# One-hot matmuls in place of the last scatter of a mixture-of-experts block

**Profile.** One profiled execution on the slowest core, in us unless ns is written; L12 is line 12 of the kernel. 1 busy time (PEld: TensorE's weight loads), 2 busy tenths in 40 slices (PEclk: granted clock), 3 DMA queues, 4 the chain that ended last, 5 costly groups with the idle time before them and its releaser, 6 DMA issues.

```text
span 1847.7 us, 20960 instructions
## 1 busy us (share of the span) xinstructions
PE 1662.7 (90%) x6926; PEld 1229.6 (67%) x6926; DVE 1382.8 (75%) x1197; ACT 1048.9 (57%) x1037; POOL 298.3 (16%) x281
## 2 busy tenths in 40 slices
PE   1799999988899469999999999999999999999871
PEld 1677678876577446767777767777767777777640
DVE  5678754766545757898898898889889889888626
ACT  2246831456622324677677677668667767766511
POOL 0400000100000010321323223132132222312100
PEclk9899999999999579999999999999999999999985
DMA  8434136221125557999999999999999999999535
GB/s 317 134 137 134 42 133 217 85 87 51 46 84 221 206 207 293 395 416 389 391 420 392 381 413 394 384 402 402 378 388 415 381 377 413 385 376 400 194 144 230
DMA packets 113856, 519.83 MB, mean 281 GB/s; under 512 B 17554, under 2 KB 50674, under 8 KB 59506
## 3 DMA queue, kind: packets, MB, share of 16 engines
q1 hardware_dynamic: 98970, 491.34, 67.9%
q0 software_dynamic: 9568, 17.23, 2.7%
q10 hardware_dynamic: 5272, 10.67, 1.6%
HBM read 514.46 MB, written 19.66 MB: 289 GB/s over the span
## 4 chain that ended last, share of the span: by engine, by line
PE 62%; DVE 16%; issue 9%; ACT 8%; DMA 3%; SPq 1%; POOL 0%; DVEq 0%; POOLq 0%; ACTq 0%
PE ps L2080 28%; PE ps L2096 13%; PE ps L1812 9%; DVE lo L1664 7%; PE ps L1997 2%; PE ps L2012 2%; PE ps L2052 2%; ACT hi L1082 2%; ACT hi L850 1%; PE ps L2067 1%; DMA xt<-x_dram 1%; PE ps L1879 1%; PE ps L1926 1%; PE ps L2060 1%; DVE gmin L1697 1%
## 5 line engine op out<-in xcount | busy, mean ns | idle before, releaser
L1664 DVE TENSOR_TENSOR lo<-raw,hi 128x2048 fp32r<-128x2048 f32 x318 | 716.8, 2286 | 156.3 <-ACT hi L1082 156.3
L1082 ACT ACTIVATE hi<-raw 128x2048 fp32r<-128x2048 f32 x318 | 596.8, 1911 | 231.1 <-PE ps L2080 216.9
L1812 PE MATMUL ps<-hT,hi 128*128 128x512 f32 x720 | 237.5, 404 | 16.7 <-DVE qbd L1423 8.2
L2080 PE MATMUL ps<-hi,x_a 128*128 128x512 f32 x864 | 242.6, 410 | 0.0
L2080 PEld LDWEIGHTS ps<-hi,x_a 128*128 128x128 f32 x864 | 162.3, 191 | 41.8 <-issue 9.4
L747 POOL TENSOR_TENSOR ticks<-eps 128x1 f32<-128x1 f32 x100 | 69.2, 692 | 744.7 <-ACT ysb L1119 721.9
L1812 PEld LDWEIGHTS ps<-hT,hi 128*128 128x128 f32 x720 | 136.8, 190 | 54.4 <-issue 15.7
L1812 PE MATMUL ps<-hT,lo 128*128 128x512 f32 x360 | 141.4, 393 | 0.0
L2080 PE MATMUL ps<-hi,x_b 128*128 128x512 f32 x480 | 137.0, 407 | 4.0 <-DVE lo L1664 2.8
L2096 PE MATMUL ps<-raw,a 128*128 128x512 f32 x288 | 129.4, 592 | 0.0
L2080 PE MATMUL ps<-raw,x 128*128 128x512 f32 x288 | 129.4, 592 | 0.0
(11 more groups left out here) (326 smaller groups left out, 2486.4 us busy)
## 6 DMA issues: line engine op xcount, KB each, us to landing
raw<-w_e_dram SPq DMA_DIRECT2D x396, 1024.0 KB, 8.8
raw<-w_ada_dram SPq DMA_DIRECT2D x24, 1024.0 KB, 6.9
raw<-w_in_dram SPq DMA_DIRECT2D x15, 1024.0 KB, 5.7
raw<-w_merge_gate_dram SPq DMA_DIRECT2D x8, 1024.0 KB, 5.2
yk<-yk_d SPq DMA_DIRECT2D x4, 2048.0 KB, 14.4
raw<-w_branch_rnn_dram SPq DMA_DIRECT2D x8, 640.0 KB, 4.4
raw<-w_branch_attn_dram SPq DMA_DIRECT2D x4, 1024.0 KB, 4.8
raw<-w_out_dram SPq DMA_DIRECT2D x4, 1024.0 KB, 4.8
```

Source lines behind the costliest of these rows:

```text
L1082: s.activation(hi[u.slot(i)][:, :], raw[i][:, :], ACT.Copy).then_inc(hi_done, 1)
L1664: v.tensor_tensor(lo[i][:, :], raw[i][:, :], hi[u.slot(i)][:, :].bitcast(F32), ALU.subtract).then_inc(split_done, 1)
L1812: last = mm(ps[:, bank, :], wk[:, k, c0:c0 + P], acts[xa][:, k0 + k, :], start=start and k == 0 and q == 0, stop=stop and k == kn - 1 and ...
L2080: last = mm(ps[:, q, :], x_, w[:, q * 512:(q + 1) * 512], start=False, stop=i == M1 - 1, skip_group_check=True)
```

**Timings so far.**

| | us |
|---|---|
| median of three runs | 1852.51 (1850.18 to 1853.71) |
| the profiled execution | 1849.45 |
| its span | 1847.7 |

**Task.**

```python
yrows = lax.map(expert_block, (xrows, block_e)).reshape(rows, D)   # (silu-like GLU) @ w_e2[e] + b_e2[e]
y = jnp.einsum('tkd,tk->td', yrows[dest_by_assign], top_w)         # weighted sum of a token's 4 rows
...
x = x + gate_f * _rmsnorm(y, g_post_ffn[l])
```

**Modification.** The last block (number n_over + 31) is not scattered. Early in the expert loop GpSimd writes zeros to the places of its rows in `yk_d`, with the same indices. The read back waits for all other scatters alone, into slots that the last down projection doesn't use. VectorE sums the read rows, and then adds the last block's rows, which TensorE brings to their tokens by a one-hot matrix (`pick_s`) times `ysb`. The bias matmuls stand around the last down projection, the transpose of the dense weights ahead of it; the dense weights are worked out before the expert loop; ScalarE, not VectorE, copies `wdT`.

```diff
+BIAS_AT, LAST_AT = (0, 2, 6, 0), (4, 2, 6, 0)
...
-            for i in range(2):
-                sp.dma_start(x2t[i][:, :, :], ...).then_inc(x2t_in, 16)
+            sp.wait_ge(chunk_used, At(LAST, n_over)(MS, W_MIX - MS + 2 * M1))
             sp.dma_start(be2[:, :], a["b_e2"][0]).then_inc(be2_in, 16)
+            sp.wait_ge(xT_done, n_over + (NE + 1))
+            sp.wait_ge(xg_in, n_over * 16 + 16 * (NE + 2))
+            sp.dma_start(x2t[:, :, :], x2_d.rearrange("(i p) d -> p i d", p=P)).then_inc(x2t_in, 16)
...
             sp.wait_ge(y_out, n_over * 16 + 16 * NE)
             for i in range(TT):
-                sp.dma_start(yk[:, i, :, :], yk_rows[i]).then_inc(yk_in[i], 16)
+                sp.dma_start(yk[i][:, :, :], yk_rows[i]).then_inc(yk_in[i], 16)
...
+            g.memset(zero_y[:, :], 0.0).then_inc(xg_zero, 1)
+            g.tensor_copy(idx_now[:, 2:3], asg_i[:, bass.DynSlice(n_over + LAST, 1)]).then_inc(idx_done, 1)
...
+            pool.indirect_dma_start(out=yk_d[:, :], out_offset=bass.IndirectOffsetOnAxis(ap=idx_now[:, 2:3].bitcast(U32), axis=0),
+                                    in_=zero_y[:, :], in_offset=None, bounds_check=SEQ * TOPK - 1, oob_is_err=False).then_inc(y_out, 16)
...
-            b = At(NE, n_over)
-            scatter(b, 1, CAP_A, b(2, 1))
...
             u = finish(n_over)
+            hi_w(u, u.chunks[0])
+            act.wait_ge(wdT_ps, 1)
+            s.activation(wdT[:, :], ps[0:NE, 0, :], ACT.Copy).then_inc(wdT_done, 1)
             hi_a(u.b, "A")
-            hi_w(u, *u.chunks)
+            hi_w(u, *u.chunks[1:])
...
+            for i in range(TT):
+                ins = v.tensor_scalar(pick_s[:, i, :], iota_f[:, :], last_t[:, 1 + i:2 + i], None, ALU.is_equal)
+            ins.then_inc(pick_done, 1)
...
+            def add_last(i):
+                c_ = yk[i][:, 0, :]
+                dve.wait_ge(last_ps, i + 1)
+                last = ps[:, LAST_AT[i]:LAST_AT[i] + 2, :].rearrange("p b n -> p (b n)")
+                v.scalar_tensor_tensor(out=c_, in0=last, scalar=last_w[:, i:i + 1], in1=c_, op0=ALU.mult, op1=ALU.add).then_inc(comb_done, 1)
...
             def finish(i):
-                c_ = comb[:, i, :]
+                dve.wait_ge(comb_done, i + 1)
+                tl.link(v.tensor_tensor(yk[i][:, 1, :], yk[i][:, 0, :], gate_f[:, :], ALU.mult))
                 dve.wait_ge(t_ssq, 2 * i + 2)
                 tl.link(v.reciprocal(ssq[:, 1, i:i + 1], ssq[:, 1, i:i + 1]))
-                tl.link(v.scalar_tensor_tensor(out=c_, in0=c_, scalar=ssq[:, 1, i:i + 1], in1=gate_f[:, :], op0=ALU.mult, op1=ALU.mult))
-                v.tensor_tensor(c_, c_, x2t[i // 2][:, i % 2, :], ALU.add).then_inc(fin_done, 1)
-
-            combine(0)
-            dve.wait_ge(x2t_in, 32)
+                v.scalar_tensor_tensor(out=yk[i][:, 2, :], in0=yk[i][:, 1, :], scalar=ssq[:, 1, i:i + 1], in1=x2t[:, i, :],
+                                       op0=ALU.mult, op1=ALU.add).then_inc(fin_done, 1)
+
+            for i in range(TT):
+                combine(i)
+            add_last(0)
+            dve.wait_ge(x2t_in, 16)
             for i in range(TT):
                 if i + 1 < TT:
-                    combine(i + 1)
+                    add_last(i + 1)
                 finish(i)
...
+            def last_rows(i):
+                for h in range(2):
+                    last = mm(ps[:, LAST_AT[i] + h, :], pick_s[:, i, :], ysb[:, h * 512:(h + 1) * 512], start=True, stop=True)
+                last.then_inc(last_ps, 1)
...
+            down_bias(0)
+            turn_a(b)
+            down_bias(1)
+            turn_down(u)
+            down_bias(2)
+            pe.wait_ge(yb_read, 1)
+            down_bias(3)
+            pe.wait_ge(pick_done, 1)
+            pe.wait_ge(y_done, b(1, 0))
+            last_rows(0)
+            for i in range(1, TT):
+                pe.wait_ge(yb_read, i + 1)
+                last_rows(i)
```

More of the change, by code:

```diff
@@ L305, in hybrid_block @@
         asgv = keep("asgv", [P, TOPK, TT])
-        idx_now = keep("idx_now", [P, 2], I32)
+        idx_now = keep("idx_now", [P, 3], I32)
+        last_w = keep("last_w", [P, TT])
+        last_t = keep("last_t", [P, 1 + TT])
         gate_m = keep("gate_m", [P, D])
@@ L397, in hybrid_block @@
         low = z("low", [P, 4, 512], F32R, 118)
-        yk = z("yk", [P, TT, TOPK, D], F32, 0)
-        comb = z("comb", [P, TT, D], F32, 64)
+        yk = [z(f"yk{i}", [P, TOPK, D], F32, 16 * i) if i < 2 else put(f"yk{i}", [P, TOPK, D], F32, slots_at + 16 * KB * (i - 2)) for i in range(TT)]
         tjunk = z("tjunk", [P, D], F32, 80)
[L402 to L406, removed]
+        wdense = z("wdense", [P, TT, NE], F32, 128)
+        wtmp = z("wtmp", [P, TOPK, TT, NE], F32, 114)
+        wdT = z("wdT", [NE, SEQ], F32, 106)
+        pick_s = z("pick_s", [P, TT, P], F32, 108)
+        x2t = z("x2t", [P, TT, D], F32, 64)
+        be2 = z("be2", [NE, DE], F32, 110)
+        zero_y = z("zero_y", [P, D], F32, 106)
         ps = ctx.enter_context(nc.psum_tensor("ps", [P, 8, 512], F32))
@@ L544, in hybrid_block @@
         yb_ps = sem("yb_ps")
+        yb_read = sem("yb_read")
+        pick_done = sem("pick_done")
+        last_ps = sem("last_ps")
         comb_done = sem("comb_done")
@@ L683, in _ @@
             load_down(At(LAST, n_over))
-            for i in range(2):
-                sp.dma_start(x2t[i][:, :, :], x2_d[i * 2 * P:(i + 1) * 2 * P, :].rearrange("(i p) d -> p i d", p=P)).then_inc(x2t_in, 16)
+            sp.wait_ge(chunk_used, At(LAST, n_over)(MS, W_MIX - MS + 2 * M1))
             sp.dma_start(be2[:, :], a["b_e2"][0]).then_inc(be2_in, 16)
+            sp.wait_ge(xT_done, n_over + (NE + 1))
+            sp.wait_ge(xg_in, n_over * 16 + 16 * (NE + 2))
+            sp.dma_start(x2t[:, :, :], x2_d.rearrange("(i p) d -> p i d", p=P)).then_inc(x2t_in, 16)
             yk_rows = yk_d.rearrange("(i p k) d -> i p k d", p=P, k=TOPK)
@@ L691, in _ @@
             for i in range(TT):
-                sp.dma_start(yk[:, i, :, :], yk_rows[i]).then_inc(yk_in[i], 16)
+                sp.dma_start(yk[i][:, :, :], yk_rows[i]).then_inc(yk_in[i], 16)
             for i in range(TT):
                 sp.wait_ge(fin_done, i + 1)
-                sp.dma_start(out_tok[i], comb[:, i, :]).then_inc(out_done, 16)
+                sp.dma_start(out_tok[i], yk[i][:, 2, :]).then_inc(out_done, 16)
             sp.wait_ge(out_done, 16 * TT)
@@ L777, in freed @@
             def freed(b, back):
-                pool.wait_ge(y_out, b(16, 16 - 16 * back))
+                pool.wait_ge(y_out, b(16, 32 - 16 * back))
                 tick(2).then_inc(ysb_free, 1)
@@ L793, in _ @@
             gather(At(1), 2, 3)
+            pool.wait_ge(order_done, 1)
+            n_over = pool.value_load(order_i[0:1, OVER_AT:OVER_AT + 1], min_val=0, max_val=N_OVER)
+            g.memset(zero_y[:, :], 0.0).then_inc(xg_zero, 1)
+            g.tensor_copy(idx_now[:, 2:3], asg_i[:, bass.DynSlice(n_over + LAST, 1)]).then_inc(idx_done, 1)
+            pool.wait_ge(xg_zero, 2)
+            pool.wait_ge(idx_done, 4)
+            tick(3)
+            pool.indirect_dma_start(out=yk_d[:, :], out_offset=bass.IndirectOffsetOnAxis(ap=idx_now[:, 2:3].bitcast(U32), axis=0),
+                                    in_=zero_y[:, :], in_offset=None, bounds_check=SEQ * TOPK - 1, oob_is_err=False).then_inc(y_out, 16)
             def iteration(b, cap):
-                scatter(b, 2, cap, b(2, 0))
-                gather(b, 2, b(2, 1))
+                scatter(b, 2, cap, b(2, 1))
+                gather(b, 2, b(2, 2))
                 freed(b, 2)
@@ L805, in _ @@
             iteration(b, CAP_A)
-            scatter(b, 1, CAP_B, b(2, 2))
+            scatter(b, 1, CAP_B, b(2, 3))
             freed(b, 1)
-            n_over = pool.value_load(order_i[0:1, OVER_AT:OVER_AT + 1], min_val=0, max_val=N_OVER)
             with pool.Fori(0, N_OVER) as t:
@@ L811, in _ @@
                     b = At(NE, t)
-                    gather(b, 2, b(2, 1))
-                    scatter(b, 1, CAP_A, b(2, 2))
+                    gather(b, 2, b(2, 2))
+                    scatter(b, 1, CAP_A, b(2, 3))
                     freed(b, 1)
-            b = At(NE, n_over)
-            scatter(b, 1, CAP_A, b(2, 1))
         @block.scalar
@@ L1193, in _ @@
                 act.wait_ge(comb_done, i + 1)
-                s.activation(tjunk[:, :], comb[:, i, :], ACT.Square, accum_out=ssq[:, 0, i:i + 1]).then_inc(t_ssq, 1)
+                s.activation(tjunk[:, :], yk[i][:, 0, :], ACT.Square, accum_out=ssq[:, 0, i:i + 1]).then_inc(t_ssq, 1)
                 act.wait_ge(t_ssq, 2 * i + 1)
@@ L1653, in _ @@
             link(v.tensor_tensor(topw[:, :, :], topw[:, :, :], ssq[:, 0, :].unsqueeze(2).to_broadcast([P, TT, TOPK]), ALU.mult))
+            for k in range(TOPK):
+                ins = v.tensor_tensor(wtmp[:, k, :, :], oh[:, TT * k:TT * k + TT, :], topw[:, :, k:k + 1].to_broadcast([P, TT, NE]), ALU.mult)
+            link(ins)
```

(41 more changed lines are left out.)

**Effect.** New time over old: 0.9967, so close to no change.

| | before | after |
|---|---|---|
| median of seven runs, us | 1850.18 (1846.65 to 1853.71) | 1843.70 (1841.89 to 1845.12) |
| ratio, 95% interval | | 0.9967 (0.9956 to 0.9978) |
| span of the profiled execution, us | 1847.7 | 1840.1 |
| TensorE / VectorE / ScalarE / GpSimd busy, us | 1662.7 / 1382.8 / 1048.9 / 298.3 | 1676.9 / 1388.2 / 1049.4 / 295.5 |

The kernel became faster by 0.33%, 6.5 us between the medians (4.1 to 8.1 by the interval); the forecast was 1841.8 us, 10.7 us under the 1852.5 of three runs.

A forecast was written before the change was run, and what follows sets the result against it. The prediction took the kernel as bound by a chain, not throughput: last down projection, scatter, read back, sums. First sum 1797 + 37 + 3 gave a span near 1837 instead of 1847.7; predicted 1841.8 us, range 1837.5 to 1846.5.

The forecast's parts named there:

- the read back starts before the last down projection instead of behind it and its scatter: Tail: with the last block out of the memory round trip, the read back needs only the scatter before it, landed at 1782.16.
- The first piece: First of the four 2 MB pieces of rows read back; forecast to land near 1790, so VectorE can sum while TensorE works.
- Where VectorE's first sum starts: Tail on VectorE: first sum at about 1797, behind the split of the last activations, put 4 to 5 us later than 1786.06.
- a tile of bias at 2.3 us: Ahead of the transposes: the split waits for the bias of one tile, 9.11/4 = 2.3 us, and for a ScalarE copy.
- VectorE's added work: VectorE's tail of 31.3 us gains the last rows' multiply, about 1.3 us per tile, 5.5 us with shifts in the finish.
- The sums of the dense weights, moved far ahead: Far ahead of the tail: the weights' sums fall into idle time of VectorE there.
- The step that failed: Tail: down projection ends near 1806; the third sum, at about 1807.5, hardly waits for its bias.
- The stated slower end: Read back lands no earlier, held behind last weights and other loads on its queue; longer tail alone shows, 1858 us; slower 0.03.

**Why the prediction was right in the main, and 3 us too low in the trace.**

The kernel became 6.5 us faster by the medians (ratio 0.9967, interval 0.9956 to 0.9978) and 7.6 us by the spans of the profiles; the forecast was 10.7 us. The forecast time of 1841.8 us was 1.9 us below the measured 1843.70; the other 2.3 us of the gain that is missing come from the kernel before, which had been put at 1852.51 from three runs and has its median at 1850.18 in seven. Below, the tail is the stretch from ScalarE's copy of the last but one block's rows (the copy) to the end of the span.

**The main cause of the gain: the read back starts before the last down projection instead of behind it and its scatter.** This was forecast, and it was shown: with that one start put back behind the down projection and the 2 us of one tile's bias, and all else of the change kept, the tail grew by 18.6 us and the kernel took 1861.62 us, 1.0052 of the kernel before. Without the early start the rest of the rearrangement is a loss. The first piece was forecast to land near 1790; issued at 1783.25, it landed 7.9 us later.

**Where VectorE's first sum starts: right, in part by luck.** The forecast put it near 1797 us, with 4 to 5 us of delay of the split of the last activations that runs ahead of it on VectorE; it started at 1796.23, and the split ran 4.9 us later than before (1790.98 against 1786.06; 4.2 counted from the copy). The one term of that delay that had a price, a tile of bias at 2.3 us, took 3.77 us, so that the whole came out is partly luck. With the transposes put ahead of the bias, the delay was gone: the split started 12.6 us after the copy, against 13.5 in the kernel before.

**VectorE's added work: right.** It was put at 5.5 us, on top of the 31.3 us before; the four operations that add the last rows take 1.28 us each, 5.1 us, and from the first sum to the end of its last operation VectorE took 40.8 us with its wait of 3.76, so 37.1 without, against 37 in the forecast.

**The sums of the dense weights, moved far ahead: no cost that shows, as forecast.** They run at 674.6 to 676.5 us. The 0.7 us by which the changed kernel comes later to the tail is older than they are: at 666.85 us it starts the matmuls that the kernel before starts at 666.21, as its clock rose later just ahead of them (granted clock 0.50 against 1.00 from 664 to 665 us).

**The step that failed: "The down projection, ready for its copy at 1801.16 before, then ends near 1806, and the third sum, at about 1807.5, hardly waits for its bias".** The third sum is that of the third of four tiles. The down projection ended near 1808.4, VectorE waited 3.76 us for the third tile's bias behind it, and the third sum started at 1810.5, 3.0 us late. From there to the end it is 29.6 us, and 1807.5 + 29.6 = 1837.1 is the forecast span, so this one step holds the 3 us by which the span missed (1840.1 against 1837): the wait of 3.76 us, less the 0.8 us by which the first sum came early. (Counted from the copy the miss is 2.4 us, as this execution came 0.7 us later to it.) With the third bias left out, VectorE did not wait, and the tail became 3.7 us shorter.

What was mis-sized in it is the bias ahead of the down projection. The forecast charged one tile at 2.3 us, the mean of four tiles in the kernel before. Two tiles stand there, around the transposes, at 3.77 and 3.78 us, since TensorE ran at its lower clock level (granted clock 0.50). The down projection, too, took 14.9 us instead of 14.0, as the clock rose 5.1 us into it and not 3.3. With both tiles of bias left out, the down projection started 5.1 us sooner and the tail was 5.7 us shorter. With the transposes alone moved ahead of them, the first sum came 5.3 us earlier, but the tail followed the down projection and lost only 2.4 us. The early sums, then, are no longer what sets the end; TensorE's order is.

The stated slower end, a read back held behind the weights on its queue, didn't come: the read back was issued at 1783.25, and VectorE waited for no piece of it. Its price, 5.7 us over the kernel before, fits the run with the read back held until behind the down projection and a tile of bias: its tail was 10.4 us longer than before, and 4.5 us of that are a read back that started later, counted from the copy, than in the kernel before.

The medians show 1.1 us less gain than the spans; the two kernels spread over 7.1 and 3.2 us between runs, so nothing is made of that difference.

**What to carry to other kernels.**

When a round trip through memory moves off the chain, look at what the waiting engine needs next and where its producer now stands: here three of four sums could run early, and the end was set by the one operand that was left behind the long matmul group. Small matmuls put ahead of a long group delay the whole group, and their price is that of the clock level where they will run (3.77 us a tile of bias here), not the mean of where they ran before (2.3 us). A last partial result can be applied by a one-hot matmul from SBUF while all other rows are already summed, and this pays only if the read back really starts early: with a late one the kernel was 0.5% slower than before.

**What the runs showed of the hardware.**

**TensorE stayed at its lower clock level through nearly 14 us of unbroken work.** Views of engine busy time by stretch (bounds in us and length, then busy us of each engine with the count of instructions, granted TensorE clock as a share of full speed, DMA share, GB/s). The changed kernel, from the first bias on, and then late in the down projection:

```profile
1784.00:1798.00 14.00, 13.86 (x27) 7.49 (x28) 7.74 (x12) 2.96 (x4) 0.00 (x0) 0.50 1.00 414
1799.00:1808.00 9.00, 9.00 (x28) 4.91 (x26) 7.57 (x6) 0.00 (x0) 0.00 (x0) 1.00 0.61 259
```

The kernel before, from the start of its down projection, ahead of which TensorE was idle for 7.4 us:

```profile
1787.00:1790.00 3.00, 3.00 (x7) 2.42 (x8) 2.97 (x6) 0.00 (x0) 0.34 (x1) 0.50 0.00 0
1791.00:1801.00 10.00, 10.00 (x32) 5.50 (x31) 0.00 (x0) 0.00 (x0) 0.00 (x0) 1.00 0.00 0
```

And the kernel without the two early tiles of bias, whose down projection starts at 1789.23:

```profile
1789.00:1793.00 4.00, 3.77 (x9) 3.00 (x10) 2.83 (x7) 1.08 (x1) 0.00 (x0) 0.50 0.96 410
1793.00:1803.00 10.00, 10.00 (x32) 5.86 (x31) 9.75 (x12) 0.00 (x0) 0.00 (x0) 0.98 1.02 437
```

In the changed kernel TensorE was busy 13.86 of 14 us, first with bias matmuls on 32 rows and transposes, and from 1793.46 with the down projection, and the granted clock stood at 0.50 (1.2 GHz) until about 1798.5. In the other two the full level (2.4 GHz) came about 3.3 and 4.1 us after the down projection began, with TensorE idle for 7.44 and 2.07 us just before. So the bias and the transposes, 9.3 us of them without a gap, did not bring the clock up; why, no run here tells. The Trainium skill, in "TensorE: Matmul & The Clock Gate", section "Why this matters for your kernels", advises keeping TensorE continuously busy to get to the higher level; in this stretch the trace doesn't agree, and the measurement decides. At the lower level a tile of bias took 3.77 us, at the full one 1.98 us (the third tile in the run whose read back was held until behind the last down projection). The length of the last down projection follows the clock: it took 14.0 us in the kernel before and 14.5 to 15.3 us in the others, with 3.3 to 5.8 us of it at the lower level, and with half of that stretch taken off it is 12.3 to 12.4 us in all six kernels (an estimate, from the granted clock by stretches of 1 us), with or without a read back beside it.

**A table load came onto the chain.** ScalarE's load ahead of its square root was hidden behind VectorE's sums in the kernel before; from its timeline:

```profile
1819.77 1.28 ACT L1196 ACT_TABLE_LOAD   x1
1819.80 3.93 DVE L1773 SCALAR_TENSOR_TENSOR comb<-yk,topw,comb 128x1024 f32<-128x1024 f32 x3
```

In the changed kernel, the chain that ended last:

```profile
1821.06 1.30 DVE yk L1810
...
1822.38 1.15 ACT tjunk L1213 x2
...
1823.55 1.28 ACT L1215
...
1825.24 0.18 DVE ssq L1816
```

VectorE idles 0.57 us for it (waiting for ScalarE's `ssq`, L1215), since only two of its operations (2.5 us) were there to cover 2.8 us of ScalarE. The Trainium skill, in "ScalarE: Activation LUTs", section "What ACT_TABLE_LOAD costs", gives about 1283 ns for a load; the trace agrees with 1.28 us.
